# Latent attention: 21 extra TensorE products around the last tokens' turnings, the first turned weights and later pairs' first units

## The edit

A helper hold_clock issues products of the identity (128x128) with 512 columns of wq into a bank of PSUM that nobody reads then. All are float32. It is called before the two turnings of the last window (three and four products), before the first unit's turning (two), and before the turnings of units 1 to 4 of the second, third and fourth pair of heads (one each): 9 + 12 products. Nothing is taken away. The one new wait, for the last window's values to be out of bank 1, stands before the first of them.

```diff
+            def hold_clock(bank, n):
+
+                for x in range(n):
+                    pe.matmul(ps[:, bank, :], ident[:, :], wq[:, x % 2, 0:HALF], start=True, stop=True)
...
                 if w == 0:
                     pe.wait_ge(g["ln"], GH)
+                if w == WIN - 1:
+                    pe.wait_ge(mha["ve"], WIN)
+                    hold_clock(1, 3)
                 turn(Ktok, 4 * w + 2, mha["qe"], w, w)
...
                     scores_of(0)
                     scores_of(1)
+                if w == WIN - 1:
+                    hold_clock(1, 4)
                 turn(Qtok, 4 * w + 4, mha["ke"], w + 1, w)
...
                 if u == 60:
                     values(14)
+                if u == 0:
+                    hold_clock(1, 2)
+                elif u > 2 * WIN and u % (2 * WIN) in (1, 2, 3, 4):
+                    hold_clock(3, 1)
                 turn_weights(u)
```

## What the kernel has to compute

```python
q_m = (rms_norm(c_q, mla_q_norm[i]) @ mla_w_uq[i]).reshape(B, S, MLA_HEADS, MLA_QK)
kv = (rms_norm(c_kv, mla_kv_norm[i]) @ mla_w_ukv[i]).reshape(B, S, MLA_HEADS, MLA_NOPE + MLA_V)
...
for blk in range(S // Q_BLOCK):
    qs, qe = blk * Q_BLOCK, (blk + 1) * Q_BLOCK
    qb, kb, vb = q[:, qs:qe], k[:, :qe], v[:, :qe]
    logits = jnp.einsum('bqhd,bkhd->bhqk', qb, kb).astype(jnp.float32) * scale
    ...
    probs = jax.nn.softmax(logits, axis=-1).astype(vb.dtype)
    outs.append(jnp.einsum('bhqk,bkhd->bqhd', probs, vb))
```

## Baseline

| what | before |
|---|---|
| time, median of 3 runs | 2472.21 us (2471.88 to 2474.28) |
| the profiled execution's own time, and its span | 2472.69 us, 2470.9 us |
| TensorE (PE) busy | 2423.6 us, 98% of the span |
| VectorE (DVE) busy | 1704.2 us, 69% |
| ScalarE (ACT) busy | 1051.5 us, 43% |
| mean granted TensorE clock | 0.996 |
| granted clock, 340 to 346 us | 0.50 |
| granted clock, 452 to 456 and 456 to 460 us | 0.53 and 0.62 |
| granted clock in the other stretches of 4 us from 372 to 544 us | 1.00 |
| first product of the first quarter's values starts | 349.87 us |

### Its profile

One profiled execution on the slowest core, in us unless ns is written; L12 is line 12 of the kernel. 1 busy time (PEld: TensorE's weight loads), 2 busy tenths in 40 slices (PEclk: granted clock), 3 DMA queues, 4 the chain that ended last, 5 costly groups with the idle time before them and its releaser, 6 DMA issues.

```text
span 2470.9 us, 29759 instructions
## 1 busy us (share of the span) xinstructions
PE 2423.6 (98%) x11494; PEld 1920.9 (78%) x11494; DVE 1704.2 (69%) x2072; ACT 1051.5 (43%) x1495; POOL 139.1 (6%) x227
## 2 busy tenths in 40 slices
PE   8999999999999999999999999999999999999997
PEld 6887755578888888888788877788878888888885
DVE  5238787745877778698873665455588877786888
ACT  5225676634433333333642333343356333334336
POOL 1002100000000010000001000000001000100001
PEclk9999999999999999999999999999999999999999
DMA  6110000133433371600134111233445433715103
GB/s 222 48 43 23 1 1 1 52 128 111 153 103 112 124 279 64 238 1 18 43 102 150 50 69 69 77 125 134 159 138 186 171 103 103 255 43 197 50 1 136
DMA packets 76245, 252.22 MB, mean 102 GB/s; under 512 B 6320, under 2 KB 6368, under 8 KB 76080
## 3 DMA queue, kind: packets, MB, share of 16 engines
q1 hardware_dynamic: 43792, 131.08, 16.6%
q0 software_dynamic: 32320, 119.32, 12.9%
HBM read 186.78 MB, written 62.91 MB: 101 GB/s over the span
## 4 chain that ended last, share of the span: by engine, by line
PE 74%; DVE 11%; issue 4%; ACT 2%; DVEq 0%; ACTq 0%
PE ps L2679 23%; PE ps L3066 20%; PE ps L3104 18%; PE ps L3234 6%; DVE opQ_lo L2097 1%; DVE opQ_lo L2094 1%; DVE spot L2139 1%; DVE Pb L1966 1%; DVE ql_raw L2134 1%; PE ps L3161 1%; PE ps L3180 1%; PE ps L2927 1%; PE ps L3170 1%; PE ps L2801 0%; DVE w_lo L1584 0%
## 5 line engine op out<-in xcount | busy, mean ns | idle before, releaser
L3104 PE MATMUL ps<-opQ_hi 128*128 128x512 f32 x896 | 350.3, 391 | 2.8 <-DVE opQ_lo L2097 2.8
L3104 PE MATMUL ps<-opQ_hi,opQ_lo 128*128 128x512 f32 x896 | 348.7, 389 | 0.0
L3104 PE MATMUL ps<-opQ_lo,opQ_hi 128*128 128x512 f32 x896 | 348.7, 389 | 0.0
L2679 PE MATMUL ps<-opP_hi,w_hi 128*128 128x512 f32 x640 | 199.6, 393 | 3.1 <-DVE opP_lo L2002 1.4
L3104 PEld LDWEIGHTS ps<-opQ_hi 128*128 128x128 f32 x896 | 168.2, 188 | 42.2 <-DVE opQ_lo L2097 7.2
L2679 PE MATMUL ps<-opP_lo,w_hi 128*128 128x512 f32 x640 | 197.2, 389 | 0.0
L2679 PE MATMUL ps<-opP_hi,w_lo 128*128 128x512 f32 x640 | 197.0, 389 | 0.0
L3104 PEld LDWEIGHTS ps<-opQ_hi,opQ_lo 128*128 128x128 f32 x896 | 168.2, 188 | 35.1
L3104 PEld LDWEIGHTS ps<-opQ_lo,opQ_hi 128*128 128x128 f32 x896 | 168.2, 188 | 34.6 <-issue 0.2
L1240 ACT ACTIVATE opQ_hi<-spot 128x1024 fp32r<-128x1024 f32 x80 | 84.9, 1061 | 235.7 <-PE ps L3104 196.7
L848 ACT ACTIVATE w_hi<-w_stage 128x1024 fp32r<-128x1024 f32 x104 | 109.3, 1051 | 175.4 <-PE ps L2679 151.8
(11 more groups left out here) (435 smaller groups left out, 4764.1 us busy)
## 6 DMA issues: line engine op xcount, KB each, us to landing
w_stage<-in_w_stream SPq DMA_DIRECT2D x104, 512.0 KB, 3.6
h_spill<-T POOLq DMA_DIRECT2D x56, 512.0 KB, 4.7
pair_raw<-in_w_stream SPq DMA_DIRECT2D x26, 1024.0 KB, 5.8
spot<-in_w_stream SPq DMA_DIRECT2D x24, 1024.0 KB, 7.1
spot<-h_spill POOLq DMA_DIRECT2D x24, 1024.0 KB, 9.4
qh_raw<-in_w_stream SPq DMA_DIRECT2D x8, 1024.0 KB, 11.7
ql_raw<-h_spill POOLq DMA_DIRECT2D x8, 1024.0 KB, 7.5
g_spill<-T POOLq DMA_DIRECT2D x16, 512.0 KB, 2.9
```

Of the source, the lines that this page charges most:

```text
L2679: mm = pe.matmul(ps[:, psum + half, :], weight, operand[:, k, half * HALF:(half + 1) * HALF], start=(begin and x == 0 and weight is wh and ...
L3104: mm = pe.matmul(ps[:, down_bank(sc, f) + m, :], weight, operand, start=(g == 0 and kt == 0 and weight is wh and operand is hi), stop=(g = ...
```

## On the chip

The kernel needs nearly the same time, 0.21% more.

The changed kernel took 2477.28 us (median of 13 runs, 2476.77 to 2479.95) against 2473.19 us (13 runs, 2470.91 to 2474.28): slower by 4.1 us between the medians, a ratio of 1.0021 with a 95% interval of 1.0014 to 1.0029.

A forecast was written before the change was run, and what follows sets the result against it. TensorE was taken as the limit or nearly so in latent attention. Last window +2.0, second and third pairs +4.8 and fourth pair -0.7 summed to +6 us: 2478.0 us, between 2473.0 and 2481.5 us.

The forecast's parts named there:

- The price rule: Latent attention: added products cost TensorE's own time beyond the idle gaps they fill, at 0.90 us per product.
- The rival, that VectorE's backlog paces the narrow units: Narrow units: VectorE's backlog hides most added products while both recoveries stay whole; about 2470 us, no separate chance given.
- a net of +2.0 us: Last window and unit 0: excess delays unit 0's turning about 4.2 us, full clock returns 2.2 us.
- the excess over the gaps: Last window's and unit 0's turnings: 1.4 + 1.9 + 0.9, about 4.2 us later start of unit 0's turning.
- the 7.5 us expected at full clock: Unit 0's turning to first values: the VectorE and ScalarE chain holds it near 7.5 us, against 9.7 before.
- +2.4 us each: Second and third pairs: four products cost 3.6 us; gaps and perhaps 0.3 us of VectorE's chain absorb part; +4.8 together.
- -0.7 us: Fourth pair: one product in the 1.25 us gap averts the clock's drop, -3.1; the other three cost +2.4.
- a premise: Latent attention: clock falls taken in the last window and fourth pair, with 1.00 already in the second and third pairs.
- the step that the second and third pairs' products buy nothing: Second and third pairs: the clock was already 1.00, so four products, 3.6 us, buy nothing.
- the step that the others give back 2.2 and 3.1 us: Keeping the clock up returns 2.2 us from unit 0's turning to first values, 3.1 us in the fourth pair.

## Afterwards

### Why the prediction was right in direction and range, and what in its sum was wrong

The prediction was +6 us, to 2478.0 us; the change measured 2477.28 us, 4.1 us more than the kernel before.

**The main cause.** The 21 products are paid in TensorE's own time in every execution, and what they save is smaller. One takes about 0.86 us on TensorE (seven around the last window's turnings: 2.58 us from the first to the turning behind three, 3.44 us behind four), 18 us in all. About half of that is hidden, most of it in gaps in which TensorE sat idle before. The other half, about 9.3 us, delays all that follows. The price of each stage is its time with the products less its time without them, both at full clock: in the last window and the first units 10.79 + 7.93 us against 7.37 + 7.96 (7.96 from the kernel with one product in the fourth pair alone, whose last window kept its clock), so 3.4; in the second and third pairs 13.90 and 13.91 us against 11.93, so 1.97 and 1.98; in the fourth 14.18 against 12.20 (from the kernel with the last window's nine products alone, whose fourth pair kept its clock), so 1.98. With the products of the second and third pairs taken out of the change, both stages went back to 11.9 us; with these eight alone they took 13.90 us and the kernel 3.8 us more than before. In the profiled execution before, the clock's two falls to 1.2 GHz cost 9.74 - 7.96 = 1.8 us and 15.33 - 12.20 = 3.1 us, 4.9 together. 9.3 less 4.9 is the 4.4 us that the two traces show between these stages; the medians show 4.1.

**The price rule was right:** what a product takes beyond the idle gap that it fills is TensorE's own time, and this decided the outcome. The rival, that VectorE's backlog paces the narrow units and hides most of the products, fell with the second and third pairs' eight products alone: they made each pair about 1.97 us longer and the kernel 3.8 us slower.

**The sizes were too large on the price side.** For the last window a net of +2.0 us was predicted and +1.6 measured: the excess over the gaps was put at 4.2 us and was 3.4, because a product took 0.86 and not 0.90 us and about 0.5 us more was hidden; what the clock gives back there was put at 2.2 us and was 1.8, because the 7.5 us expected at full clock from unit 0's turning to the first values, for which no row was given, measured 7.96. For the second and third pairs +2.4 us each was predicted and 1.97 and 1.98 measured. In the second pair the first product cost 0.05 us (unit 16's turning to unit 17's: 1.88 against 1.83), the second its full time (unit 17's to unit 18's, behind the long values: 5.34 against 4.44), and the third and fourth together 1.02 us. While TensorE spends time on them, VectorE and ScalarE get ahead, and TensorE then waits less: the idle 0.65 and 0.24 us before units 17 and 21 are gone from the changed kernel's rows. For the fourth pair -0.7 us was predicted, and the two traces show -1.15. The runs do not bear that gain out: the last window's nine products alone took 2472.44 us, and with the fourth pair's four added 2474.62, so the four cost 2.2 us between the medians, about their whole price of 1.98. The intervals of these two kernels against the kernel before overlap (0.9995 to 1.0013, 1.0005 to 1.0023), so the size is not settled.

**The step that failed is a premise: that the clock falls where the one trace showed it, in every execution.** From that came both the step that the second and third pairs' products buy nothing, since the clock was 1.00 there, and the step that the others give back 2.2 and 3.1 us. Neither holds in general. In two other profiled executions with no products in the third pair (of the kernels with the last window's nine alone, and with one product in the fourth pair alone) the clock fell there, and the pair's long values took 5.15 and 5.06 us instead of 3.46. In two executions with the old code in the last window (with the second and third pairs' eight alone, and with that one product alone) it stayed at 1.00, and from unit 0's turning to the first values took 7.95 and 7.96 us without any product. In one execution (with the last window's nine alone) the fourth pair had the same idle gaps as in the trace before (0.88, about 0.5 and 1.25 us), no products, and no fall. That the sum came so near is thus partly luck: the one trace before happened to hold falls worth 4.9 us, close to what they cost on average. The runs' spans show the variation too: the kernel before, in 33 runs, spread from 2467.4 us at a mean clock of 0.998 to 2472.4 us at 0.995, while twelve of the changed kernel's 13 spans lie between 2475.0 and 2475.9 us, all at 0.998. So the change does steady the clock; it pays a fixed 9.3 us to be rid of falls that cost, by the estimate below and by the 4.1 us between the medians, some 4 to 5 us in a typical execution.

A check on that last figure: with the last window's products alone, the one run at a mean clock of 0.999 had a span of 2469.8 us. Less their price of 3.4 us, the kernel before without falls is estimated at 2466.4 us; plus 9.3 us, the changed kernel at 2475.7, where its spans lie. The change without the second and third pairs' products gives the same: its profiled execution shows no fall from 200 to 504 us, and its span of 2471.8 us less the prices of 3.4 and 2.0 is 2466.4. The median span before was 2470.3 us in the later series, so falls cost it about 3.9 us. This is good to about 1 us: spans of one kernel at one mean clock differ by as much (2475.0 to 2475.9 us at 0.998).

The Trainium skill's page "TensorE: Matmul & The Clock Gate", section "Part 1: The HAM clock gate (the "warmup" mystery)", says that the gate follows how busy the engine has lately been, that the window in which this is watched "doesn't reset when your kernel starts", and that the moment at which the clock rises therefore varies between runs. The traces agree as to the rise, if the products' pace is taken for the clock: at the start it went from one product in about 0.85 us to one in 0.46 us after 11.2 us in the kernel before and after 13.6 us in the changed one. That falls vary as well is shown by the code near 230 us, which is the same in all six kernels: there the clock fell in four of six executions.

**What stays open.** What products at one place do to falls elsewhere was not separated: the prices and savings of single stages do not simply add up in the medians. With only the second and third pairs' products taken out of the change, about 1 us more was measured than these stages explain (2474.62 us against 2473 to 2474 expected), and three of its eleven runs had a lower clock and took 2477.1 to 2477.7 us; where the clock fell in those was not traced. A single product in the 1.25 us gap of the fourth pair cost nothing (2.10 us between the turnings on either side, with it and without) and the kernel took 2469.73 us, 2.35 under the median of before, with eight of eleven spans at 2468.7 us or less against one of 33; but its interval against the kernel before, 0.9985 to 1.0003, does not settle a gain, nor is it shown that the product averted a fall.

### What to carry to other kernels

A product that only keeps the clock up is free as far as it fits into a gap in which TensorE waits anyway, and costs its whole time where TensorE has work ready: size it by the gap, and put none behind a long run of products (the one behind the long values cost 0.90 us). Before paying for it, ask how often the clock falls there: one trace shows one execution's falls, while the mean granted clock and span of many runs show what they cost on average. Here 9.3 us were paid in each execution against 4 to 5 us.

### What the runs showed of the hardware

The clock's falls differ between executions of the same code with the same idle gaps: near 230 us it fell in four executions of six, and in the fourth pair of heads gaps of 0.88, about 0.5 and 1.25 us were followed by a granted clock of 0.53 in one execution, 0.77 in another and 1.00 in a third. The traced fall in the fourth pair cost 3.1 us, most of it in long values without a wait (5.86 us instead of 3.46); the one in the last window cost 1.8 us (9.74 instead of 7.96 from unit 0's turning to the first values), among units in which TensorE also waits for VectorE and ScalarE.
